# Encoder block on eight cores: a written table of units for the last head of A and for branch B, bf16 weight copies in DRAM, and gate product four moved ahead of the last product with values

**Profiler page.** How to read it: one execution, slowest core, us unless ns; L and a number is a source line. 1 busy time by engine, 2 the same in 40 slices (tenths; PEclk the granted TensorE clock), 3 DMA queues, 4 the chain that set the end, 5 groups by cost and what they waited for, 6 DMA issues and landing times.

```text
span 2315.1 us, 36521 instructions; the slowest of 8 cores (2296.9 to 2315.1 us)
## 1 busy us (share of the span) xinstructions
PE 2229.1 (96%) x11952; PEld 1135.0 (49%) x11952; DVE 1227.6 (53%) x2150; ACT 1224.5 (53%) x2380; POOL 194.5 (8%) x328
## 2 busy tenths in 40 slices
PE   4899999999999999999999997999999999999998
PEld 2455555555555554554555553444444444444443
DVE  4777777777777788656776662122121211212433
ACT  5687878878787887777788882111111111111322
POOL 3100010010001001010100000000000100000000
PEclk9999999999999999999999999999999999999999
DMA  8778787676878758998899999444444644438473
GB/s 236 156 105 122 108 111 114 101 124 98 116 105 115 113 91 115 149 166 137 138 167 163 162 157 120 70 72 82 82 75 72 109 83 82 73 55 229 119 219 143
DMA packets 606647, 280.86 MB, mean 121 GB/s; under 512 B 560464, under 2 KB 586448, under 8 KB 599808
## 3 DMA queue, kind: packets, MB, share of 16 engines
q1 hardware_dynamic: 562016, 192.19, 43.6%
q0 software_dynamic: 44448, 86.33, 25.5%
HBM read 208.54 MB, written 16.78 MB: 97 GB/s over the span
## 4 chain that ended last, share of the span: by engine, by line
PE 85%; DVE 5%; issue 3%; DMA 3%; ACT 2%; SPq 1%; DVEq 0%; ACTq 0%
PE psB L602 26%; PE psA L733 10%; PE psB L733 9%; PE psB L635 8%; PE psA L663 8%; PE psA L782 5%; PE psA L751 5%; PE psB L782 5%; PE psB L751 5%; PE psA L685 4%; DMA wt<-x 2%; DMA wt<-p 1%; SPq L1305 1%; ACT p L837 1%; DVE psB L1115 1%
## 5 line engine op out<-in xcount | busy, mean ns | idle before, releaser
L602 PE MATMUL psB<-u,wr 128*128 128x512 bf16 x3328 | 840.8, 380 | 10.9 <-DVE qx L1121 8.4
L837 ACT ACTIVATE p<-psA 128x1024 bf16<-128x1024 f32 x512 | 524.6, 1025 | 157.0 <-PE psA L663 97.0
L602 PEld LDWEIGHTS psB<-u,wr 128*128 128x128 bf16 x3328 | 320.1, 98 | 362.7 <-issue 19.7
L837 ACT ACTIVATE p<-psA,ssq 128x1024 bf16<-128x1024 f32 x238 | 265.2, 1114 | 109.8 <-PE psA L685 105.9
L663 PE MATMUL psA<-kx,qx 96*128 96x512 bf16 (+7 forms) x1216 | 313.3, 345 | 1.6 <-DVE kx L982 1.6
L1233 POOL DMA_DIRECT2D wr<-w_in x266 | 156.2, 596 | 1775.1 <-PE psB L602 1165.1
L733 PE MATMUL psB<-u,wr 128*128 128x512 bf16 x1024 | 227.0, 380 | 2.6 <-DVE p L1079 2.6
L733 PE MATMUL psA<-u,wr 128*128 128x512 bf16 x1024 | 226.4, 379 | 0.0
L663 PEld LDWEIGHTS psA<-kx,qx 96*128 96x128 bf16 (+1 forms) x1216 | 116.9, 98 | 108.2 <-issue 2.3
L1031 DVE TENSOR_TENSOR p<-p 128x2048 bf16<-128x2048 bf16 x128 | 156.8, 1225 | 13.3
L733 PEld LDWEIGHTS psB<-u,wr 128*128 128x128 bf16 x1024 | 100.4, 98 | 123.8 <-issue 3.7
(11 more groups left out here) (193 smaller groups left out, 2560.6 us busy)
## 6 DMA issues: line engine op xcount, KB each, us to landing
wr<-w_in POOLq DMA_DIRECT2D x66, 512.0 KB, 5.1
wr<-w_in POOLq DMA_DIRECT2D x200, 128.0 KB, 6.0
wt<-x SPq DMA_DIRECT2D x16, 1024.0 KB, 8.7
wr<-w_proj POOLq DMA_DIRECT2D x32, 512.0 KB, 5.1
u<-x SPq DMA_DIRECT2D x10, 1024.0 KB, 7.3
out<-u SPq DMA_DIRECT2D x9, 1024.0 KB, 9.0
wr<-x SPq DMA_DIRECT2D x4, 1024.0 KB, 18.1
vr<-w_out POOLq DMA_DIRECT2D x2, 2048.0 KB, 17.6
```

Source lines behind the costliest of these rows:

```text
L602: r = eng.matmul(PS[BANK[x]][:, :], lhsT=w[:, kc, :], rhs=u_tokens(kc, x[2] * BS, BS), start=(kc == 0), stop=(kc == KC - 1))
L837: eng.activation(out=dst[:, half * 1024:(half + 1) * 1024], in_=pair(i), func=AF.Exp, scale=scale, accum_out=asum(T, m, half)).then_inc(*u ...
```

**Timings so far.**

| what | value |
|---|---|
| median of 3 runs | 2373.47 us (2312.23 to 2557.22) |
| profiled execution: its own time, span | 2316.67 us, 2315.1 us |
| spans of the 8 cores | 2296.9 to 2315.1 us |
| busy: PE, DVE, ACT, POOL | 2229.1, 1227.6, 1224.5, 194.5 us |
| granted TensorE clock, mean of each core | 0.995 to 0.998 |
| DMA queue of SyncE (transposes, x): packets, MB, share of 16 engines | 562016, 192.19, 43.6% |
| DMA queue of GpSimd (weights): packets, MB, share of 16 engines | 44448, 86.33, 25.5% |

**Task.**

```
u = rms_norm(x, norm_g);  z = u @ w_in                      # 2048 tokens x 2048, w_in 2048 x 10752
aq, ak, av, ag, bq, bk, bv, bg, gm = split(z)
# A: 8 heads, two softmax maps each (width 64), ALiBi, values of width 128
w  = softmax(s1 - slope*|i-j|) - lam * softmax(s2 - slope*|i-j|)
oa = rms_norm(w @ av) * (1 - lam_init) * silu(ag)
# B: 8 query heads of width 128 on 2 key/value heads, q and k rms-normed and rotated (rope)
ob = softmax(rope(norm(bq)) @ rope(norm(bk)).T * scale) @ bv * silu(bg)
ga, gb = split(sigmoid(gm))
h  = x + (ga * (oa @ w_proj_a) + gb * (ob @ w_proj_b)) @ w_out
out = rms_norm(h, final_g)
```

**Change tried.** The lists for A's last head (7) and for B's eight heads (8 to 15) are written out as a table. It holds the same units and the same products with values. In head 8 the table has 12 units and 6 products with values, where there were 10 and 8; in the last head it has 5 and 9, where there were 6 and 8. The query units stand earlier and the products with values later. Of the weights that are loaded before the end of the rows, 21 chunks (128 partitions x 2048) are first copied in DRAM from float32 to bf16, a quarter chunk after each of the tiles 4 to 87 of branch A, on GpSimd's queue, and later loaded from that copy. All loads of that part now go in four parts. Gate product four (gate(1, "gb")) stands ahead of the product with values 127 instead of behind it. VectorE has one more wait, on an instruction of its own, before it writes a KP buffer.

```diff
--- before.py
+++ after.py
@@ -35,7 +35,7 @@
 SEMS = ("pj", "sc", "pv", "nr", "ot",
         "nm", "ve", "ex", "em", "sq", "ln", "rs", "tw", "gt", "fn",
         "sm", "xb", "kv", "ns", "wn", "sg", "oc", "qd", "ep", "kp", "rp", "sw", "ro", "mm", "mg", "ad", "rd", "mz", "xt", "ud", "ua",
-        "dc0", "dc1", "dng", "drope", "dcid", "dvs0", "dvs1", "daug", "dk1", "dfg", "dlast") \
+        "dc0", "dc1", "dng", "drope", "dcid", "dvs0", "dvs1", "daug", "dk1", "dcp", "dfg", "dlast") \
     + tuple(f"dt{i}" for i in range(NPB)) \
     + tuple(f"dw{i}" for i in range(NW)) + tuple(f"dx{i}" for i in range(NX)) + tuple(f"do{i}" for i in range(NX)) \
     + tuple(f"dwo{i}" for i in range(4))
@@ -76,6 +76,45 @@
 
 
 
+
+
+UNITS = {
+    7: [
+        ("kB", 0, 0), ("pv", 54), ("q", 7, 3), ("g", 7, 0), ("pv", 55), ("kB", 0, 1), ("g", 7, 1), ("pv", 56),
+        ("qB", 0, 0), ("vB", 0, 0), ("pv", 57), ("kB", 0, 2), ("vB", 0, 1), ("pv", 58), ("g", 7, 2),
+        ("kB", 0, 3), ("pv", 59), ("qB", 0, 1), ("vB", 0, 2), ("pv", 60), ("vB", 0, 3), ("g", 7, 3),
+        ("pv", 61)],
+    8: [
+        ("gB", 0, 0), ("pv", 62), ("gB", 0, 1), ("qB", 0, 2), ("vB", 1, 0), ("pv", 63), ("qB", 0, 3),
+        ("gB", 0, 2), ("pv", 64), ("qB", 1, 0), ("pv", 65), ("vB", 1, 1), ("pv", 66), ("qB", 1, 1),
+        ("vB", 1, 2), ("pv", 67), ("vB", 1, 3), ("gB", 0, 3)],
+    9: [
+        ("pv", 68), ("qB", 1, 2), ("pv", 69), ("gB", 1, 0), ("pv", 70), ("gB", 1, 1), ("pv", 71), ("gB", 1, 2),
+        ("qB", 1, 3), ("pv", 72), ("kB", 1, 0), ("pv", 73), ("qB", 2, 0), ("pv", 74), ("gB", 1, 3), ("pv", 75),
+        ("qB", 2, 1), ("pv", 76), ("qB", 2, 2)],
+    10: [
+        ("pv", 77), ("qB", 2, 3), ("pv", 78), ("gB", 2, 0), ("gB", 2, 1), ("pv", 79), ("qB", 3, 0),
+        ("gB", 2, 2), ("pv", 80), ("qB", 3, 1), ("pv", 81), ("kB", 1, 1), ("pv", 82), ("gB", 2, 3), ("pv", 83),
+        ("gB", 3, 0), ("pv", 84), ("kB", 1, 2)],
+    11: [
+        ("qB", 3, 2), ("pv", 85), ("kB", 1, 3), ("pv", 86), ("qB", 3, 3), ("pv", 87), ("gB", 3, 1), ("pv", 88),
+        ("qB", 4, 0), ("pv", 89), ("gB", 3, 2), ("pv", 90), ("gB", 3, 3), ("pv", 91), ("qB", 4, 1)],
+    12: [
+        ("pv", 92), ("qB", 4, 2), ("pv", 93), ("qB", 4, 3), ("pv", 94), ("gB", 4, 0), ("pv", 95), ("gB", 4, 1),
+        ("pv", 96), ("qB", 5, 0), ("gB", 4, 2), ("pv", 97), ("pv", 98), ("qB", 5, 1), ("pv", 99), ("gB", 4, 3),
+        ("pv", 100)],
+    13: [
+        ("qB", 5, 2), ("pv", 101), ("gB", 5, 0), ("pv", 102), ("pv", 103), ("qB", 5, 3), ("pv", 104),
+        ("gB", 5, 1), ("gB", 5, 2), ("pv", 105), ("pv", 106), ("qB", 6, 0), ("pv", 107), ("qB", 6, 1),
+        ("pv", 108), ("gB", 5, 3)],
+    14: [
+        ("pv", 109), ("qB", 6, 2), ("pv", 110), ("qB", 6, 3), ("gB", 6, 0), ("pv", 111), ("gB", 6, 1),
+        ("pv", 112), ("qB", 7, 0), ("gB", 6, 2), ("pv", 113), ("qB", 7, 1), ("pv", 114), ("gB", 6, 3),
+        ("pv", 115), ("qB", 7, 2), ("pv", 116)],
+    15: [
+        ("pv", 117), ("pv", 118), ("gB", 7, 0), ("qB", 7, 3), ("pv", 119), ("gB", 7, 1), ("pv", 120),
+        ("gB", 7, 2), ("pv", 121), ("pv", 122), ("pv", 123), ("gB", 7, 3), ("pv", 124), ("pv", 125)],
+}
 
 
 def fill_order():
@@ -89,34 +128,11 @@
                    ("g", h, 2), pv[4], ("v", h + 1, 0), ("g", h, 3), pv[5], ("v", h + 1, 1),
                    ("q", h + 1, 1), pv[6], ("v", h + 1, 2), ("v", h + 1, 3), pv[7], ("q", h + 1, 2)]
         else:
-            row = [("kB", 0, 0), pv[0], ("q", 7, 3), ("g", 7, 0), pv[1], ("kB", 0, 1),
-                   ("g", 7, 1), pv[2], ("qB", 0, 0), ("vB", 0, 0), pv[3], ("kB", 0, 2),
-                   ("vB", 0, 1), pv[4], ("kB", 0, 3), ("g", 7, 2), pv[5], ("qB", 0, 1),
-                   ("vB", 0, 2), pv[6], ("g", 7, 3), ("vB", 0, 3), pv[7]]
+            row = UNITS[7]
         if h == 0:
             row = [("q", 0, 3), ("v", 0, 3), ("k", 1, 0), ("k", 1, 1), ("g", 0, 0)] + row[6:]
         out.append(row)
-    for h in range(8):
-        J = 64 + 8 * h
-        row = [("qB", h, 2), ("pv", J - 2), ("gB", h, 0), ("pv", J - 1), ("qB", h, 3), ("pv", J), ("gB", h, 1),
-               ("pv", J + 1), ("qB", h + 1, 0), ("pv", J + 2), ("gB", h, 2), ("pv", J + 3), ("qB", h + 1, 1),
-               ("pv", J + 4), ("gB", h, 3), ("pv", J + 5)]
-        if h == 0:
-            row = [("gB", 0, 0), ("pv", 62), ("qB", 0, 2), ("gB", 0, 1), ("pv", 63), ("qB", 0, 3), ("gB", 0, 2),
-                   ("pv", 64), ("qB", 1, 0), ("pv", 65), ("vB", 1, 0), ("pv", 66), ("qB", 1, 1), ("pv", 67),
-                   ("pv", 68), ("vB", 1, 1), ("gB", 0, 3), ("pv", 69)]
-        if h == 1:
-            row.insert(11, ("vB", 1, 3))
-            row.insert(5, ("vB", 1, 2))
-        if h == 2:
-            row.insert(11, ("kB", 1, 1))
-            row.insert(5, ("kB", 1, 0))
-        if h == 3:
-            row.insert(8, ("kB", 1, 3))
-            row.insert(3, ("kB", 1, 2))
-        if h == 7:
-            row = row[:8] + [("gB", 7, 2), ("pv", J + 2), ("pv", J + 3), ("gB", 7, 3), ("pv", J + 4), ("pv", J + 5)]
-        out.append([x for x in row if x[0] != "qB" or x[1] < 8])
+    out += [UNITS[h] for h in range(8, 16)]
     return out
 
 
@@ -269,6 +285,8 @@
             J = x[1]
             g = ("g", J // 8, J % 8 // 2) if J < 64 else ("gB", J // 8 - 8, J % 8 // 2)
             assert DVE_ROW[("silu", g)] < (DVE_ROW[("norm", x)] if J < 64 else d + 1), (x, d, DVE_ROW[("silu", g)])
+            g = (g[0], g[1] + 1, g[2]) if J // 8 not in (7, 15) else ("gB", 0, g[2])
+            assert J >= 120 or DVE_ROW[("silu", g)] >= DVE_ROW[("norm" if J < 64 else "first", x)], (x, g)
 
 
 check_orders()
@@ -439,6 +457,10 @@
 WSLOT, WBEFORE = weight_slots()
 
 
+COPIED = [k for k in WORDER[:N_RING + NW] if k[0] in ("gB", "ga", "gb", "yz") or k[0] in ("qB", "kB", "vB") and k[1] > 0]
+COPY_T0 = 4
+
+
 def program(nc, known):
     def din(name, shape):
         return nc.dram_tensor(name, list(shape), F32, kind="ExternalInput").ap()
@@ -456,6 +478,8 @@
     kaug_d = din("kaug", [64, S])
     crope_d = din("crope", [128, 256])
     out_d = nc.dram_tensor("out", [S, D], F32, kind="ExternalOutput").ap()
+
+    wcopy_d = nc.dram_tensor("w_copy", [len(COPIED), 128, KC * 128], BF16).ap()
 
     stack = ExitStack()
     sems = {n: stack.enter_context(nc.semaphore("s_" + n)) for n in SEMS}
@@ -759,8 +783,8 @@
         gate(0, "gb")
         pe.wait_ge(*of("ex", NR - 1))
         gate(1, "ga")
+        gate(1, "gb")
         weights_by_values(127, 0, NB)
-        gate(1, "gb")
         for n in range(64):
             if n >= 2:
                 gate(n, "ga")
@@ -1082,6 +1106,7 @@
             dve.wait_ge(*of("pj", x))
             if KP_BEFORE[x] is not None:
                 dve.wait_ge(*of("tw", KP_BEFORE[x]))
+                dve.wait_ge(*of("rp", (KP_BEFORE[x], 2)))
             eng.tensor_scalar(out=KP[KP_SLOT[x]], in0=PS[BANK[x]][:, :], scalar1=gains[x[0]], scalar2=None, op0=ALU.mult).then_inc(*up("kp", x))
 
         def tables(half, tb):
@@ -1209,6 +1234,16 @@
     def gpsimd_program(eng):
         pool = Eng(eng)
 
+        def weight_rows(key):
+            if key[0] == "yz":
+                return wp_d[key[2]]
+            return win_d[CHUNK[key[0]] + key[-1 if key[0] in ("ga", "gb") else 1]]
+
+        def copy_quarter(n):
+            key, j = COPIED[n // 4], n % 4
+            eng.dma_start(out=wcopy_d[n // 4][:, j * 512:(j + 1) * 512], in_=weight_rows(key)[:, j * 512:(j + 1) * 512]).then_inc(
+                *up("dcp", (key, j), 16))
+
         def ring(i):
             key = WORDER[i]
             slot = WSLOT[key]
@@ -1221,13 +1256,10 @@
             for p in LENT:
                 if LENT[p][1] == key:
                     pool.wait_ge(*of("dt%d" % p, LAST_IN[p]))
-            if key[0] == "yz":
-                src = wp_d[key[2]]
-            elif key[0] in ("ga", "gb"):
-                src = win_d[CHUNK[key[0]] + key[2]]
-            else:
-                src = win_d[CHUNK[key[0]] + key[1]]
-            parts = 4 if NW <= i < N_RING + 2 else 1
+            src = wcopy_d[COPIED.index(key)] if key in COPIED else weight_rows(key)
+            if key in COPIED:
+                pool.wait_ge(*of("dcp", (key, 3)))
+            parts = 4 if NW <= i < N_RING + NW else 1
             n = 2048 // parts
             for j in range(parts):
                 eng.dma_start(out=WR[:, slot * 2048 + j * n:slot * 2048 + (j + 1) * n], in_=src[:, j * n:(j + 1) * n]).then_inc(
@@ -1255,7 +1287,15 @@
             positions(KX[1][m], kaug_d, "dk1", m)
         pool.wait_ge(*of("xb", NB - 3))
         ring(3)
-        for i in range(4, len(WORDER)):
+        at = 4
+        for n in range(4 * len(COPIED)):
+            T = COPY_T0 + n
+            while WBEFORE[WORDER[at]][0] in ("k", "q", "v", "g") and DONE_ROW.get(WBEFORE[WORDER[at]] + (3,), -1) < 4 * T:
+                ring(at)
+                at += 1
+            pool.wait_ge(*of("wn", T))
+            copy_quarter(n)
+        for i in range(at, len(WORDER)):
             ring(i)
```

**Forecast.** The prediction took TensorE to bound the kernel, so only its waits around the change could be won. From 2315 us it took 12, 7 and 1 us off and added 2 us of costs: 2297 us, range 2278 to 2330 us.

**After the run.** New time over old: 0.995, so faster.

With the change the kernel took 2298.4 us (median of five runs, 2296.2 to 2301.9). The ratio to the kernel before is 0.995, 95% interval 0.9934 to 0.9965: the change makes it half a per cent faster, 8 to 15 us by the interval. The median before, 2373.47 us, can't be set beside 2298.4, because in some executions of these kernels two or more cores have a lower granted clock and the time is 2320 us and far more. By it the kernel before took 2312.2 us and the changed kernel 2298.3, so the change is worth about 14 us; in the two series of experiments the kernel before took 2310.4 and 2310.2 us.

What follows compares the result with a forecast made beforehand.

Steps and rivals of the forecast that it cites:

- Waits for rotated queries: TensorE's waits for rotated queries, 8.4 us, and squares of the keys, 3.9 us: earlier query units win about 7 of 12.3 us.
- The handover from B to the gate products: End of B, TensorE idle 1410 to 1420 us: bf16 sources relieve nearly full DMA engines, ending most transpose lag; 12 us won.
- The 2 us for the clock: Part of the 12 us at the handover, where the granted clock falls to 0.74: 2 us won besides 10 us of lag.
- The copies' cost: Branch A: quarter-chunk copies lift the DMA share from 0.75 to about 0.92; charged 1 us, as B ran without waits at 0.93.
- the other transpose wait: TensorE's third wait around the change, 2.9 us for a transpose, of which 1 us was counted as won.
- The 1 us charged for the last head: The last head has less filling work under the new lists, which costs 1 us more.
- Gate product four: At the handover: moving it alone wins nothing, as product 126 is what waits.
- The other side: Branch A: copies and transposes collide, each of 84 tiles waits 0.5 us; 20 us won becomes a 22 us loss, 2337 us.

**Why the prediction came near the time but had its largest part wrong.**

The prediction was 2297 us, 0.8% less than the 2315 us of the profiled execution before. The kernel took 2298.4 us, which is 0.5% less than the kernel before (ratio 0.995, interval 0.9934 to 0.9965). That the two times are so close is luck: the errors of the terms cancel in part, and the sum began from a profiled execution that was itself some 3 to 5 us above the usual 2310 to 2312. The change was worth about 14 us where 18 were forecast, and its largest term, 12 us for the end of branch B, was the one that failed.

**The main cause.** The gain comes from the order of the units. The written table alone, with float32 weights and the gate product in its old place, took 2296.4 us against 2310.4 us: 14.0 us less, and the full change gained about 14 us. Seven of its twelve executions took 2295.5 to 2297.2 us, where the fastest of 31 before took 2308.9. The copies alone changed nothing that can be measured (1.0013, interval 0.9992 to 1.0033), and neither did the gate product alone (1.0004, interval 0.9992 to 1.0017).

**Waits for rotated queries: right cause, size a little low.** The prediction counted 7 of 12.3 us of waits on rotated queries and squared keys. On the two cores that never waited for a transpose, branches A and B together became 8.2 and 9.8 us shorter. On one of them all waits of TensorE from 690 to 1500 us fell from 20.4 to 12.1 us. It had stopped six times, 8.4 us in all, in the third and fourth heads of B and just behind them. There the four key units of the second group had been inserted between the query units, and a projection unit waited for a PSUM bank whose query unit had not been rotated yet. The new lists spread the key units over three heads and place the query units earlier. With the new lists for A's last head and B's first four heads alone, these waits were gone and the kernel took 2298.6 us against 2310.2 us, 11.6 us less (ratio 0.9951, interval 0.9904 to 0.9997), with transpose waits of 1.2 to 6.4 us left at the end of B. Which single move in these lists does it was not isolated. The rest of the table gives a little back: waits of products with values on the output of the one before rose from 1.5 to 3.8 us.

**The handover from B to the gate products: this step failed, in its mechanism and its size.** The prediction read a DMA share of 0.93 at the end of B, said that full DMA engines make the transposes lag, and gave the cure (12 us) to the halved weight loads. With the new order alone the share was 0.95 and the lag was gone, but for 1.6 us on one core. The cause is a collision: in the old order one weight load of 512 KB starts 2 to 3 us behind the fourth last transpose and shares the engines with the last ones. On the slowest core it took 18.7 us to land, the slowest transpose 20.1 us, and TensorE waited 10.4 us. With that one load held until the last transposes had landed, and nothing else changed, it landed in 5.1 to 6.5 us on the eight cores, none of the four last transposes took over 10.7 us, and no core waited for one at the handover. The new order holds the load back in just this way: the load's ring slot is lent to a buffer of probabilities, and in the new order the very last tile uses it. The loads from bf16 copies cure the same wait on their own (0 us at the handover on all cores), so the change carries two cures for one wait, and the second brings nothing.

The Trainium skill, page "DMA: Bandwidth & Descriptors", section "Issuing engines are not separate DMA queues", says that DMAs started by different engines run on the same 16 DMA engines and interleave. The trace agrees: a load from GpSimd's queue and transposes from SyncE's stretched each other. The load took 18.7 us beside them and 5.9 without, the slowest of the last four transposes 20.1 and 9.4 us.

The size was off too. The prediction took the 10.4 us of the slowest core of one execution as what the time would win. The waits for transposes on the other cores were 0 to 6.8 us, and with the load held back the time fell by 3.5 us, not 12. The 2 us for the clock were near what that one core paid: behind the wait the granted clock was 0.51, half of full speed, from 1420 to 1425 us, and TensorE was busy for 4.73 us of that stretch, so by an estimate from these two numbers it lost about 2.4 us.

**The copies' cost: too small.** The prediction charged 1 us, as B had run without waits at a share of 0.93. With the copies made and not used the kernel was 0.4% slower (1.0039, interval 1.0013 to 1.0064), 4 us by the fastest executions and 6 us by the faster halves. The share in A rose to 0.94, as forecast (0.92), and the median landing of a transpose from 4.3 to 6.6 us. TensorE doesn't feel that on most cores. But on one core in the changed kernel, and on one with the copies and the loads from them alone, A became 3.5 and 4.3 us longer, while ScalarE waited 12.6 and 12.7 us for buffers whose transpose was late, and in both it was the core that set the time. That these waits are the whole cost of the copies is likely and not shown. A share says how full the engines are; the cost came where a transfer had too little slack.

**The two small terms.** Of the other transpose wait, 2.9 us at the start of B on the slowest core, 1 us was counted. No core has such a wait in the changed kernel; whether the change or chance took it away isn't shown. The 1 us charged for the last head was a little low: the waits between products with values grew by 2.3 us.

**Gate product four: right.** It was said to win nothing, since the product before it was the one that waited, and alone it won nothing.

**The other side.** Copies and transposes were to collide in A at a price of 0.5 us for each of 84 tiles, 42 us. They do collide, but cost far less than that: with the copies unused A was at most 1.7 us longer on the six cores whose mean clock was 0.996 or more.

**What to carry to other kernels.**

When the last wait of a stage is for a DMA, look at what else was issued within its time of flight before blaming the mean load: one early load of 1 MB of float32 cost the slowest core 10.4 us, and with it held back no product waited for these weights. Buffers that are chosen by a program from the order of work decide when prefetches start, so a reordering can move a transfer that the diff never names. Read a wait on every core and not on the slowest alone; what all cores have (8.4 us here) is won in full, and what one core has by chance is won only in part.

**What the runs showed of the hardware that was not expected.**

DRAM to DRAM copies with a cast, a quarter chunk for each tile on GpSimd's queue, make the transposes issued between 300 and 500 us land later (median 6.6 us instead of 4.3, shortest 5.5 instead of 4.3), while TensorE's busy time there stays the same. Loads of 128 KB pieces landed in 6.2 us (median, 840 to 1460 us) from float32 in the kernel before, in 4.3 us from the bf16 copy in the same order of units, and in 3.2 us from it in the changed kernel. And at the handover even the issue of a transpose became slow: 10.6 and 9.0 us for two of them, where the four before and the one behind took 2.0 to 3.2 us.
